# Routing logits from the other operand side, rows rounded after the choice, no first scatter, and another order at two layer borders

**Profile.** One profiled execution on the slowest core, in us unless ns is written; L12 is line 12 of the kernel. 1 busy time (PEld: TensorE's weight loads), 2 busy tenths in 40 slices (PEclk: granted clock), 3 DMA queues, 4 the chain that ended last, 5 costly groups with the idle time before them and its releaser, 6 DMA issues.

```text
span 2173.4 us, 26580 instructions
## 1 busy us (share of the span) xinstructions
PE 2120.5 (98%) x10002; PEld 1736.0 (80%) x10003; DVE 1648.7 (76%) x2373; ACT 1397.9 (64%) x2006; POOL 25.6 (1%) x28
## 2 busy tenths in 40 slices
PE   8999999989999999999999999989999999999998
PEld 6778888778888888888888888878778878778876
DVE  5655556689999999999999999976656765565765
ACT  6554447467777777777777777765455655445663
POOL 0000000000000000000000000000110000020000
PEclk9999999989999999999999999999999999999999
DMA  6345553279999899999999899945434444533432
GB/s 268 136 167 188 192 176 136 77 283 371 375 356 385 329 376 354 372 345 368 375 356 375 329 376 359 371 151 194 155 136 139 149 155 172 180 136 136 156 136 97
DMA packets 77510, 537.24 MB, mean 247 GB/s; under 512 B 10672, under 2 KB 10928, under 8 KB 12736
## 3 DMA queue, kind: packets, MB, share of 16 engines
q1 hardware_dynamic: 77088, 535.38, 65.9%
q10 hardware_dynamic: 288, 0.10, 0.0%
HBM read 534.40 MB, written 1.05 MB: 246 GB/s over the span
## 4 chain that ended last, share of the span: by engine, by line
PE 93%; DVE 4%; ACT 1%; issue 1%; DMA 0%; ACTq 0%; DVEq 0%
PE bank L235 28%; PE bank L237 28%; PE bank L236 27%; PE bank L755 4%; PE bank L2488 1%; PE bank L2487 1%; DVE w_low L210 1%; DVE w_low L213 1%; PE bank L1845 1%; PE bank L1869 1%; ACT w_high L202 0%; PE bank L2533 0%; PE bank L2532 0%; DVE xT_low L480 0%; DVE hy_u L3031 0%
## 5 line engine op out<-in xcount | busy, mean ns | idle before, releaser
L235 PE MATMUL bank<-w_high,xT_high 128*128 128x512 f32 x1072 | 429.8, 401 | 12.4 <-DVE w_low L210 5.8
L210 DVE TENSOR_TENSOR w_low<-ring,w_high 128x1024 fp32r<-128x1024 f32 x232 | 285.5, 1231 | 202.2 <-ACT w_high L202 197.2
L237 PE MATMUL bank<-w_high,xT_low 128*128 128x512 f32 x1072 | 420.9, 393 | 0.0
L236 PE MATMUL bank<-w_low,xT_high 128*128 128x512 f32 x1072 | 420.4, 392 | 0.0
L202 ACT ACTIVATE w_high<-ring 128x1024 fp32r<-128x1024 f32 x232 | 245.3, 1057 | 231.1 <-PE bank L237 224.3
L235 PE MATMUL bank<-w_high,moe_x_high 128*128 128x512 f32 x896 | 359.0, 401 | 1.5 <-DVE moe_x_low L1861 1.5
L237 PE MATMUL bank<-w_high,moe_x_low 128*128 128x512 f32 x896 | 350.4, 391 | 0.0
L236 PE MATMUL bank<-w_low,moe_x_high 128*128 128x512 f32 x896 | 349.7, 390 | 0.0
L213 DVE TENSOR_TENSOR w_low<-ring,w_high 128x1024 fp32r<-128x1024 f32 x232 | 285.0, 1228 | 0.0
L235 PEld LDWEIGHTS bank<-w_high,xT_high 128*128 128x128 f32 x1072 | 203.1, 189 | 57.4 <-issue 10.4
L205 ACT ACTIVATE w_high<-ring 128x1024 fp32r<-128x1024 f32 x232 | 242.9, 1047 | 0.0
(11 more groups left out here) (345 smaller groups left out, 3131.9 us busy)
## 6 DMA issues: line engine op xcount, KB each, us to landing
moe_ring<-in_moe_tiles SPq DMA_DIRECT2D x144, 1024.0 KB, 5.8
ring<-in_hy_tiles SPq DMA_DIRECT2D x103, 1024.0 KB, 4.8
ring<-in_moe_tiles SPq DMA_DIRECT2D x96, 1024.0 KB, 5.7
ring_wide<-in_moe_tiles SPq DMA_DIRECT2D x96, 1024.0 KB, 5.8
ring<-in_ffn_tiles SPq DMA_DIRECT2D x17, 1024.0 KB, 4.7
ring_wide<-in_ffn_tiles SPq DMA_DIRECT2D x16, 1024.0 KB, 4.8
ring_wide<-in_gla_in_tiles SPq DMA_DIRECT2D x6, 1024.0 KB, 9.3
ring<-in_sb_in_tiles SPq DMA_DIRECT2D x6, 1024.0 KB, 4.8
```

The source lines that it names most:

```text
L210: self.nc.vector.tensor_tensor(self.low[:, place, FIRST], memory[:, FIRST], self.high[:, place, FIRST].bitcast(F32), ALU.subtract).then_in ...
L235: nc.tensor.matmul(out, x[0], w[0], start=start, stop=False, **more)
L236: nc.tensor.matmul(out, x[0], w[1], start=False, stop=False, **more)
L237: return nc.tensor.matmul(out, x[1], w[0], start=False, stop=stop, **more)
```

**Old kernel.**

| what | value |
|---|---|
| median of three runs | 2174.46 us |
| the profiled execution | 2175.24 us |
| its span | 2173.4 us |
| TensorE busy | 2120.5 us (98%) |
| VectorE busy | 1648.7 us (76%) |
| ScalarE busy | 1397.9 us (64%) |
| chain that ended last | TensorE 93%, VectorE 4%, ScalarE 1%, issue 1% |

**Task.**

```python
for layer in range(DEPTH):                      # DEPTH = 2
    if layer < N_A:
        h = h + gla_mixer(rms_norm(h, attn_norm[layer]), ...)
    else:
        ...
        h = h + stick_breaking_mixer(rms_norm(h, attn_norm[layer]), k_shared, v_shared, sb_w_q[ib], sb_w_out[ib])
    hn = rms_norm(h, ffn_norm[layer])
    if layer % 2 == 0:
        h = h + swiglu(hn, ffn_w_gate[i], ffn_w_up[i], ffn_w_down[i])        # (silu(hn Wg) * (hn Wu)) Wd
    else:
        h = h + moe_swiglu(hn, moe_w_router[i], moe_w_gate[i], moe_w_up[i], moe_w_down[i])

def moe_swiglu(h, w_router, w_gate, w_up, w_down):
    logits = (h @ w_router).astype(jnp.float32)                              # 256 x 8
    top_val, top_idx = lax.top_k(logits, TOP_K)                              # TOP_K = 2
    top_w = jax.nn.softmax(top_val, axis=-1)
    gates = jnp.sum(jax.nn.one_hot(top_idx, N_EXPERTS, dtype=jnp.float32) * top_w[..., None], axis=-2)
    ...                                                                      # out += gates * swiglu of each expert
```

**Modification.** Four places.

- Into the SwiGLU: its first weight tile is prepared in the attention block, by ScalarE before it evicts the turned first half of h and by VectorE likewise. The turn of h's second half moves from behind the first gate-up half-tile (both token tiles) to between its two token tiles. Its evictions move ahead of the third weight tile's preparation.
- Stick-breaking: VectorE's `block_out(3)` moves ahead of a weight tile; TensorE's `tile_out(1, 0, 0)` moves behind `values(2)` and `values(3)`; `o_high` and `o_low` of 2 and 3 move ahead of the last weight tile.
- `route`: the router's weights become the left (loaded) operand, so 24 matmuls of 256 columns take the place of 48 of 8 columns; the transposed logits are copied to SBUF and turned back by two small transposes. VectorE forms the rows and their low parts after the choice and not ahead of the logits. The first gather goes by row halves.
- The scatter of zeros, its additions and the memsets of `y` and `selT` are gone.

```diff
@@ gla @@
-                tiles(16)
+                tiles(17)
                 tail.act(act, 0)
...
                 add(0, 1)
+                tiles(17)
                 tail.dve(dve, 0)
@@ ffn @@
+                        if (c, half, t) == (0, 0, 0):
+                            head.pe(pe, 1)
...
-                    if c == 0:
-                        head.pe(pe, 1)
-                    else:
+                    if c:
                         turn(c - 1)
...
+                W.prepare(act, "act", first + 2)
+                head.act(act, 1)
                 W.prepare(act, "act", first + SPLIT)
                 head.squares(act, 1)
-                head.act(act, 1)
...
+                W.prepare(dve, "dve", first + 2)
+                head.dve(dve, 1)
                 W.prepare(dve, "dve", first + SPLIT)
                 head.total(dve)
-                head.dve(dve, 1)
@@ stick_breaking @@
-                tile_out(1, 0, 0)
                 values(2)
                 values(3)
+                tile_out(1, 0, 0)
...
-                tiles(16)
                 o_high(2)
                 o_high(3)
+                tiles(16)
...
                 stayed(0)
+                block_out(3)
                 tiles(10)
                 stayed(1)
-                block_out(3)
...
-                tiles(16)
                 o_low(2)
                 o_low(3)
+                tiles(16)
@@ moe @@
+            if by_rows:
+                for odd in range(2):
+                    for t in range(TT):
+                        pe.wait_ge(K.s_xn, t + 1)
+                        for g, b in enumerate(GATHERED):
+                            for i in range(2):
+                                last = nc.tensor.matmul(B[b][:, odd * 2 * P:(odd + 1) * 2 * P], rows[i][:, t, (2 * g + odd) * P:(2 * g + odd + 1) * P],
+                                                        sel[:, t, :], start=((i, t) == (0, 0)), stop=((i, t) == (1, 1)))
+                            if odd and t:
+                                last.then_inc(G.gath, 1)
+                return
...
-                    pe_run(pe, G, pair, pair, lambda: scatter(pe, G, pair * 2), lambda: gather(pe, G, pair + 1, pair * STEPS + STEPS - 1))
+                    pe_run(pe, G, pair, pair, lambda: scatter(pe, G, pair * 2 - 1) if pair else None, lambda: gather(pe, G, pair + 1, pair * STEPS + STEPS - 1))
...
-                for x in y:
-                    nc.vector.memset(x[:].bitcast(F32), 0.0).then_inc(G.yv, 1)
-                nc.vector.memset(selT[:].bitcast(F32), 0.0).then_inc(G.gst, 1)
                 W.prepare(dve, "dve", first + 1)
                 gathered_dve(dve, G, 0)
...
-                    dve_run(dve, G, pair, PER + SPLIT, lambda: scattered(dve, G, pair * 2), ...
+                    dve_run(dve, G, pair, PER + SPLIT, lambda: scattered(dve, G, pair * 2 - 1) if pair else None, ...
@@ route, TensorE @@
+                for k in range(KC):
+                    if k % 4 == 0:
+                        for t in range(TT):
+                            head.operand(pe, k // 4, t)
+                    last = matmul3(nc, B[0][0:E, 0:S], tuple(w[:, k, :] for w in K.wr), tuple(x[:, k, :] for x in K.xT),
+                                   start=(k == 0), stop=(k == KC - 1))
+                last.then_inc(s_mm, 1)
+                pe.wait_ge(s_lgT, 1)
                 for t in range(TT):
-                    for k in range(KC):
-                        if k % 4 == 0:
-                            head.operand(pe, k // 4, t)
-                        last = matmul3(nc, B[0][:, t * E:(t + 1) * E], tuple(x[:, k, t * P:(t + 1) * P] for x in K.xT),
-                                       tuple(w[:, k, :] for w in K.wr), start=(k == 0), stop=(k == KC - 1))
+                    last = nc.tensor.transpose(B[1][:, 4 * E + t * E:4 * E + (t + 1) * E], lgT[:, t * P:(t + 1) * P], K.ident[0:E, 0:E])
                 last.then_inc(s_mm, 1)
@@ route, ScalarE @@
+                act.wait_ge(s_d, 1)
+                nc.scalar.activation(ex[:], ex[:], ACT.Exp).then_inc(s_ex, 1)
                 for t in range(TT):
                     act.wait_ge(s_rows, t + 1)
                     nc.scalar.activation(rows[0][:, t, :], K.xn[:, t, :], ACT.Copy).then_inc(s_high, 1)
-                act.wait_ge(s_d, 1)
-                nc.scalar.activation(ex[:], ex[:], ACT.Exp).then_inc(s_ex, 1)
@@ route, VectorE @@
+                dve.wait_ge(s_mm, 1)
+                nc.vector.tensor_copy(lgT[:], B[0][0:E, 0:S]).then_inc(s_lgT, 1)
                 head.scaled(dve)
-                ...                              # rows (xn), then their low parts
-                dve.wait_ge(s_mm, 1)
-                then(nc.vector.tensor_tensor(lg[:], B[0][:, 0:TT * E]...
+                dve.wait_ge(s_mm, 2)
+                then(nc.vector.tensor_tensor(lg[:], B[1][:, 4 * E:4 * E + TT * E]...
...
                 nc.vector.tensor_tensor(ex[:], lg[:], st[:, 0, :]..., ALU.subtract).then_inc(s_d, 1)
+                ...                              # rows (xn)
-                dve.wait_ge(s_mm, 2)
+                dve.wait_ge(s_mm, 3)
                 dve.wait_ge(s_ch, 1)
                 then(nc.vector.tensor_tensor(posm[:, :, 0:E], B[1][:, 0:TT * E]..., ch[:], ALU.mult))
                 choose(dve)
+                ...                              # the rows' low parts
                 dve.wait_ge(s_ex, 1)
```

More of the change, by code:

```diff
@@ L1763, with __init__ @@
 class ExpertSems:
-    def __init__(self, nc, ctx, prefix, stream, first, value, start):
+    def __init__(self, nc, ctx, prefix, stream, first, value, scattered_before):
         (self.sel, self.gath, self.xh, self.xg, self.silu, self.hid, self.tp, self.hh, self.hT, self.ya, self.yv, self.gps,
@@ L1773, in __init__ @@
         self.value = value
-        self.start = start
+        self.scattered_before = scattered_before
 SCATTERED = ((2, 0, 0), (7, 1, 0), (3, 0, 1), (6, 1, 1))
@@ L1822, in moe @@
         y = (sb("y_high", [P, D], F32R), sb("y_low", [P, D], F32R))
-        G = ExpertSems(nc, K.ctx, "moe_", W, first, lambda u, n: (W.landing[run0[u][1]], n * per_slot[run0[u][1]] + run0[u][2]), 1)
+        G = ExpertSems(nc, K.ctx, "moe_", W, first, lambda u, n: (W.landing[run0[u][1]], n * per_slot[run0[u][1]] + run0[u][2]), lambda n, q: n or q)
         slot_numbers = K.const("slots")
@@ L1834, in moe, with gather @@
         GATHERED = (2, 3, 7, 6)
-        def gather(pe, G, n, turned):
+        def gather(pe, G, n, turned, by_rows=False):
             pe.wait_ge(G.sel, n + 1)
-            pe.wait_ge(K.s_xn, TT)
+            if by_rows:
[9 more added lines that the diff above has]
+                return
             for g, b in enumerate(GATHERED):
@@ L1931, in turn_sel @@
             def turn_sel(q):
[L1932 to L1935, removed]
+                if G.scattered_before(n, q):
+                    pe.wait_ge(G.add, n * 8 + 4 * q)
                 mine = sel[:, :, q * P:(q + 1) * P].bitcast(F32)
@@ L1950, in pe_run @@
                     pe.wait_ge(G.hT, n * STEPS + N + 1)
-                    scatter(pe, G, n * 2 + G.start)
+                    scatter(pe, G, n * 2)
                 if s == STEPS - 1:
@@ L1976, in finished @@
                 act.wait_ge(G.half, n * 2 + q + 1)
-                if G.start or q:
-                    act.wait_ge(G.sc, n * 8 + 4 * (q + G.start))
-                act.wait_ge(G.gst, n * 2 + q + 1 + G.start)
+                if G.scattered_before(n, q):
+                    act.wait_ge(G.sc, n * 8 + 4 * q)
+                act.wait_ge(G.gst, n * 2 + q + 1)
                 nc.scalar.activation(y[0][:, 0:512], B[0][:], ACT.Copy, scale=slot_gate[:]).then_inc(G.ya, 1)
@@ L2027, in dve_run @@
                 if s == N + 1:
-                    scattered(dve, G, n * 2 + G.start)
+                    scattered(dve, G, n * 2)
                 dve.wait_ge(G.silu, n * STEPS + s + 1)
@@ L2068, in _ @@
             def _(pe):
-                gather(pe, G, 0, None)
+                gather(pe, G, 0, None, True)
                 overflows["PE"] = overflowing(K, pe, table)
                 for pair in range(PAIRS):
-                    pe_run(pe, G, pair, pair, lambda: scatter(pe, G, pair * 2), lambda: gather(pe, G, pair + 1, pair * STEPS + STEPS - 1))
-                scatter(pe, G, E)
+                    pe_run(pe, G, pair, pair, lambda: scatter(pe, G, pair * 2 - 1) if pair else None, lambda: gather(pe, G, pair + 1, pair * STEPS + STEPS - 1))
+                scatter(pe, G, E - 1)
             @block.scalar
@@ L2093, in _ @@
                 for pair in range(PAIRS):
-                    dve_run(dve, G, pair, PER + SPLIT, lambda: scattered(dve, G, pair * 2), lambda: make_sel(dve, G, pair + 1, slot_numbers[:, 0:P]),
+                    dve_run(dve, G, pair, PER + SPLIT, lambda: scattered(dve, G, pair * 2 - 1) if pair else None, lambda: make_sel(dve, G, pair + 1, slot_numbers[:, 0:P]),
                             lambda: gathered_dve(dve, G, pair + 1))
```

(23 more changed lines are left out.)

**Predicted.** TensorE, 98% busy, was taken to bound the kernel, waiting for VectorE where the change acts; 3.3 (SwiGLU) + 1.6 (stick-breaking) + 3.6 (routing) = 8.5 us gave 2166.0 us, range 2162.5 to 2169.5 us.

**After the run.** Change in run time: -0.38%.

The kernel with the change takes 2166.68 us (median of 6 runs, 2166.03 to 2166.96), the kernel before on the same occasion 2174.99 us (6 runs, 2173.38 to 2175.66). The ratio is 0.9962, 95% interval 0.995 to 0.9975: about 8.3 us faster, with an interval of some 5 to 11 us.

What follows compares the result with a forecast made beforehand.

Steps and rivals of the forecast that it cites:

- the last term: Routing and first expert pair: earlier first gate-up, no zero scatter or its additions, together 3.6 us.
- SwiGLU, forecast 3.3 us: SwiGLU entry: two 2.0 us waits and the low clock after each go, a new wait comes; 3.3 of some 7 us kept.
- a new wait of 3 us: SwiGLU: TensorE ends first gate-up near 143 us, first hidden tile comes near 146; one stretch at 1.2 GHz follows.
- Stick-breaking, forecast 1.6 us: Stick-breaking: moved projection covers the 1.4 us output-operand wait; the 1.6 us before the third turn mostly returns; 1.6 us together.
- Routing and the first pair, forecast 3.6 us: Experts' start: first gate-up about 1.5 us earlier, missing scatter 1.8 us off TensorE, VectorE's additions 2.4 us gone; together 3.6 us.
- The slower ending: Gather, first pair's gate-ups (4.8 us), scores and SwiGLU (1.6 us each) at 1.2 GHz, values' weights 1.4 us late: 2175.4 us; slower 0.02.
- the rival: The strongest way to end slower: new waits keep TensorE at 1.2 GHz, 2175.4 us; chance of slower by over 0.2% 0.02.

**Why the forecast came out, and which of its steps was mis-sized.**

The forecast was 2166.0 us, made of three terms: 3.3 us from the entry to the SwiGLU, 1.6 from stick-breaking, 3.6 from routing and the first expert pair. The measured time is 2166.68 us, and the stages gave 3.3, 1.5 and 4.2 us, less 0.6 in the attention ahead of them. The main cause of the gain is that less work stood in VectorE's queue in front of TensorE at two borders: at the experts, because the memsets, a scatter of zeros and its additions were left out (3.3 to 4.0 us, TensorE's own eight matmuls of 1.8 us among them), and at the SwiGLU, because a tile was prepared earlier and h turned earlier (3.3 us). That the sum came so near is in part luck: the 0.6 us that the last term had too little and the 0.6 us that the first stage gave back cancel.

**SwiGLU, forecast 3.3 us.** The forecast said that two waits of 2.0 us go, with the stretches at 1.2 GHz behind them, and that a new wait of 3 us for the first hidden tile (the Silu of one product times the other) arises, with one such stretch. The first two are gone, and the granted clock is 1.00 from 124 to 143.5 us, where it was 0.83 over 132 to 146 before. The new wait is 2.5 us long, from 143.5 to 146.0 us, and after it the granted clock is 0.57 over 146 to 150 us. The wait is the Silu table's load (1.28 us) with the Silu and VectorE's product behind it. The forecast's own terms add up to less than it kept: two waits of 2.0 us and two stretches of 1.6 us are 7.2 us, less 3 and 1.6 they leave 2.6. With the wait as measured they leave 3.1. The mechanism was right; that 3.3 was hit is in part luck. The Trainium skill, "ScalarE: Activation LUTs", section "What ACT_TABLE_LOAD costs", gives 1283 ns for the load and a drain of some 1380 ns beside it at each switch. This trace agrees on the load; of the drain it shows nothing, as the load starts at 143.61 us, right behind ScalarE's instruction before it (to 143.59), and the Silu at 144.90, right at the load's end. Here the measurement decides. With the old entry put back in the changed kernel, the stage was 3.3 us longer again (207.57 against 204.24) and the time 2170.13 us. That the clock stretch is worth 1.6 us can be seen by accident: in one profiled execution of a kernel with the very same entry (the changed kernel with the scatter of zeros put back) the clock stayed at 1.00 over 146 to 150, and the stage took 202.65 us.

**Stick-breaking, forecast 1.6 us.** The forecast said that the projection moved behind the values covers a 1.4 us wait, and that moving `block_out(3)` mostly pays itself back. Measured: the 1.4 us wait is gone and the stage 1.5 us shorter; and with `block_out(3)` put back where it was, the stage was as short (101.83 against 102.05 us), with 1.6 us of wait at the third turn and 0.6 at the next scores matmuls in place of none and 2.6. So that move bought nothing. That the covered wait came from the moved projection, and not from the output's operand that is made ahead of a weight tile, is argued from the trace; no run parted the two.

**Routing and the first pair, forecast 3.6 us, measured 4.2: the mis-sized term.** The forecast gave the experts' first gate-up (their first products with weights) 1.5 us and the scatter's matmuls 1.8, with little more for the additions. In the trace the first gate-up came 1.9 us sooner, TensorE's eight matmuls are 1.8, and some 0.6 more are left at the turn of the first hidden tile, 4.3 us sooner in all; in the kernel before, TensorE waited there 0.4 us for that tile, which came last in VectorE's queue, behind the additions. The size of the scatter of zeros was spread over these parts and so was not seen whole: with it alone taken out of the kernel before, the stage was 3.3 us shorter and the time 2.5 us (interval 0.9 to 5.0); with it alone put back in the changed kernel, the stage was 4.0 us longer. It is nearly the whole term; the rest, 0.2 to 0.9 us, is about what profiles of kernels with the same code differ by here (0.7 us).

**What the faster logits bring.** The forecast had the 24 matmuls end about 6 us after ScalarE's first eviction of h's second half, and they ended after 5.0, so the logits came 4.1 us sooner than before (6.06 against 10.19). Next to none of it arrived: with the old operands, the old order and the old gather together put back in the changed kernel, the logits came 3.9 us later, the gather 1.8, and the turn of the first hidden tile 0.5; the time, 2167.12 us, is not to be told from 2166.68. VectorE must form the rows, their low parts and the choice in whichever order; with the choice early, the gather waits 3.3 us for the rows' low parts. The 1.8 us that reach the gather go behind it: its matmuls ran slower (6.1 against 5.3 us from the first to the last), and by halves TensorE stands 1.3 us for the gathered rows' low parts after it, where the old gather, bank by bank, let it go on at once. No run put that gather alone back. With the new order kept and only the 48 old matmuls put back, the turn came 1.3 us later, of logits that came 2.4 us later; the time, 2167.94 us, does not show it. My estimate for that kernel, 4.1 us, was wrong twice: the first 30 or so of the 48 matmuls ran at 2.4 GHz (0.11 us apart, the rest 0.21), in the kernel before only the first 12, and so did more of the gather behind them (granted clock 0.70 over 452 to 459 us, against 0.59 over 451 to 458).

**The slower ending**, 2175.4 us, asked for 1.2 GHz through the gather and the first pair's 24 gate-up matmuls and after each new wait, and for weights of the values that come 1.4 us late. The gather did run mostly at 1.2 GHz (granted clock 0.58 over 451.3 to 457.8 us), but so did the kernel before (0.61 over 457.5 to 463.5); the gate-ups behind it ran at 1.00 (459 to 462). TensorE waited for no weight of the values. After the 2.6 us wait that now stands ahead of the scores the clock stayed at 1.00 in the changed kernel's profiled execution; it fell in those of two kernels with the same stick-breaking code (103.5 and 103.7 us for the stage in place of 102.0). That part of the rival is real, worth some 1.5 us, as much as the stage had gained, and comes and goes between kernels that have the same code in that place.

**What to carry to other kernels.**

Where TensorE waits for an in-order engine, add up that engine's whole queue from the last common event to the operand: feeding its head sooner (logits 3.9 us sooner, 0.5 us gained) brings little while the same work stands between; taking work out (4.8 us of memsets and additions, 3.4 us gained at the hidden tile) brings most of its length until the next engine sets the pace. Reordering pays where it carries work into time in which the engine stood idle, as with the SwiGLU's first tile (3.3 us with the earlier turn). A dummy operation that only makes a loop uniform has to be priced on each engine that takes part in it, not only on the one that bounds the kernel. A wait that is split or moved but not removed gives nothing back.

**What the runs showed of the hardware that was not expected.**

With the scatter of zeros put back in the changed kernel, everything from the second pair's gather to the end grew by 2.8 us. TensorE's wait between the experts and the first hybrid layer grew by 3.7 us, to 7.4, though it waits there for the same additions; in the other seven kernels it is 3.6 to 4.0 us. The chain of waits of that kernel:

```profile
1442.91 2.48 DVE h L1889 x4
1445.39 4.34 issue
1449.73 1.02 PE bank L755 x4
```

And of the changed kernel:

```profile
1439.95 2.49 DVE h L1889 x4
1442.43 0.62 issue
1443.05 1.06 PE bank L755 x4
```

In both, TensorE passes a branch around the code for overflowing experts before it turns h. In the first, the timeline shows a weight load of the turn soon after the additions, and then nothing until 1449.73:

```profile
1446.19 0.18 PEld L755 LDWEIGHTS bank<-consts_sb,h 128*128 128x128 f32 x1 [4.32 <-DVE h L1889]
```

So 3.4 us were lost behind the turn's first instruction. The only DMA traffic in that gap is two packets of instruction queues, at some 1447.0 and 1447.4 us; in the changed kernel a like pair falls at some 1443.3 and 1444.0, when TensorE has gone on already. The Trainium skill, "Runtime: NRT & Kernel Launch", section "Instruction fetch mechanics", says that a taken branch to a target outside the pages that an engine holds forces a fetch before it goes on. The packets in the gap would fit with a late fetch, but they are over 2.3 us before TensorE goes on, and no run isolated it: why TensorE stood there in that kernel alone stays open.

The granted clock after one and the same wait was not the same from kernel to kernel. After the 2.5 us wait in the SwiGLU entry it was 0.57 over 146 to 150 us in the changed kernel, 0.59 to 0.62 in three others with that entry,

```profile
146.00:150.00 4.00, 3.98 (x10) 3.17 (x11) 2.72 (x3) 1.63 (x2) 0.00 (x0) 0.57 0.98 386
```

and 1.00 in the one with the zero scatter back, whose code up to there is the same:

```profile
146.00:150.00 4.00, 4.00 (x19) 3.27 (x18) 2.29 (x2) 0.85 (x1) 0.00 (x0) 1.00 1.00 420
```

Ten against nineteen matmuls in 4 us. After the 2.6 us wait ahead of the scores it fell in two of five kernels. Two such places can make some 3.2 us between two profiles (an estimate, twice the 1.6 us that the SwiGLU took less where the clock stayed), so a stage's difference below 1.6 us is not to be read from one profile where such a wait stands in it.
